# Reordering the load and modulation start of a fp32 transformer layer, and moving GpSimd's rotary and softmax work to VectorE and ScalarE

### What does this kernel compute?

```python
cond = jax.nn.silu(c)
mod = cond @ mod_w[i] + mod_b[i]
sh_m, sc_m, gt_m, sh_f, sc_f, gt_f = jnp.split(mod[:, None, :], 6, axis=-1)
h = rms_norm(x, norm_g[i, 0]) * (1.0 + sc_m) + sh_m
y = swa_sink_attention(h, swa_w_qkv[j], swa_w_o[j], swa_sinks[j], cos, sin)
x = x + gt_m * rms_norm(y, norm_g[i, 1])
h = rms_norm(x, norm_g[i, 2]) * (1.0 + sc_f) + sh_f
x = x + gt_f * rms_norm(swiglu(h, ffn_w_in[i], ffn_w_out[i]), norm_g[i, 3])

def swa_sink_attention(h, w_qkv, w_o, sinks, cos, sin):
    ...
    q = apply_rope(q, cos, sin) * (HEAD_DIM ** -0.5)
    k = apply_rope(k, cos, sin)
    ...
    p = jax.nn.softmax(jnp.concatenate([s, sink], axis=-1), axis=-1)[..., :-1]
    o = jnp.einsum('bnhgqk,bnkhd->bnqhgd', p.astype(v_band.dtype), v_band)
    return o.reshape(B, T, dq) @ w_o
```

### What was edited?

On the SyncE queue each chunk's three weight blocks are issued back to back, then the next chunk's eight shift and scale blocks (before, four of them followed each of the first two weight blocks). On TensorE `sums(0)` runs ahead of the transposes of x, `columns(0)` ahead of `sums(1)`, and in each chunk the sums and columns for the next one follow the three whole projections. VectorE computes x's mean square without the angles of the rotary tables ahead of it; the angles are computed in the first chunk, the tables finished in the second. The gains and modulation bias get a semaphore and an earlier place in their queue. VectorE takes both rotary products over from GpSimd, and ScalarE the normalisation of the other half of the heads; the reciprocal of the denominators comes ahead of the rotation in a step.

```diff
@@ -162,7 +162,7 @@
         acc_step = sem("acc_step")
         cz_zero, g_step, g_evac, reduced, mod_added = (
             sem(n) for n in ("cz_zero", "g_step", "g_evac", "reduced", "mod_added"))
-        cb_in = sem("cb_in")
+        cb_in, g_in = sem("cb_in"), sem("g_in")
         c_in, k_in, x_in, x1_in = sem("c_in"), sem("k_in"), sem("x_in"), sem("x1_in")
         consts = sem("consts")
         id_zero, id_done = sem("id_zero"), sem("id_done")
@@ -178,8 +178,8 @@
         qk_pe, qT_done, kT_done = sem("qk_pe"), sem("qT_done"), sem("kT_done")
         sc_pe, sc_read, rmax, m_ready, es_sum, es_done = (
             sem(n) for n in ("sc_pe", "sc_read", "rmax", "m_ready", "es_sum", "es_done"))
-        p_exp, den_sum, r_ready, p_act, p_pool = (
-            sem(n) for n in ("p_exp", "den_sum", "r_ready", "p_act", "p_pool"))
+        p_exp, den_sum, r_ready, p_act = (
+            sem(n) for n in ("p_exp", "den_sum", "r_ready", "p_act"))
         pt_pe, pt_act = sem("pt_pe"), sem("pt_act")
         pv_pe, oThi_done, oT_ready = sem("pv_pe"), sem("oThi_done"), sem("oT_ready")
         vc, diag_done, diag_pe, grow_done = sem("vc"), sem("diag_done"), sem("diag_pe"), sem("grow_done")
@@ -245,7 +245,8 @@
                 for e in range(3):
                     if 3 * c + e < 11:
                         load_first_w(3 * c + e)
-                    if c < 3 and e < 2:
+                if c < 3:
+                    for e in range(2):
                         for j in range(GP):
                             load_g(2 * c + 2 + e, j)
             for j in range(MPN):
@@ -336,7 +337,9 @@
 
             for b in range(HB):
                 act.dma_start(x0[:, b], x[b * P:(b + 1) * P, :]).then_inc(x_in, 16)
-            for dst, src in ((posi, pos), (freq, invf), (gcol, gT), (mbias, modbT), (sinkp, sinks)):
+            for dst, src in ((gcol, gT), (mbias, modbT)):
+                act.dma_start(dst[:], src).then_inc(g_in, 16)
+            for dst, src in ((posi, pos), (freq, invf), (sinkp, sinks)):
                 act.dma_start(dst[:], src).then_inc(k_in, 16)
             act.wait_ge(c_in, 16)
             act.wait_ge(cz_zero, 1)
@@ -350,14 +353,19 @@
                 act.wait_ge(xrs, b + 1)
                 A(x0[:, b], x0[:, b], ACT.Copy, scale=rstd[:, b:b + 1]).then_inc(xn, 1)
 
+            def sums_out(n):
+
+                act.wait_ge(g_step, GP * (n + 1))
+                if n >= 2:
+                    act.wait_ge(reduced, n - 1)
+                A(gacc[:, n % 2], ps[:, 6 + n % 2], ACT.Copy).then_inc(g_evac, 1)
+
+            sums_out(0)
             for b in range(HB):
                 for r in range(4):
                     act.wait_ge(xt, 4 * b + r + 1)
                     A(nT[:, 4 * r:4 * r + 4, b * P:(b + 1) * P],
                       ps[:, X_BANKS[4 * b + r]].rearrange("p (k t) -> p k t", t=P), ACT.Copy).then_inc(nT_done, 1)
-            act.wait_ge(setup, 12)
-            A(ropeC[:, :, 0:HALF], ropeC[:, :, 0:HALF], ACT.Sin).then_inc(sines, 1)
-            A(ropeS[:, :, HALF:], ropeS[:, :, HALF:], ACT.Sin).then_inc(sines, 1)
 
             def half_ready(sig, count, q, b):
 
@@ -367,17 +375,7 @@
                     act.wait_ge(pe_done, 4 * q + 4)
 
 
-            def sums_out(n):
-
-                act.wait_ge(g_step, GP * (n + 1))
-                if n >= 2:
-                    act.wait_ge(reduced, n - 1)
-                A(gacc[:, n % 2], ps[:, 6 + n % 2], ACT.Copy).then_inc(g_evac, 1)
-
-            sums_out(0)
             sums_out(1)
-            act.wait_ge(cb_in, 16)
-            A(cb[:, :], cb[:, :], ACT.Silu).then_inc(silu_c, 1)
             for c in range(4):
                 act.wait_ge(hf_done, c + 1)
                 A(hThi[:, 4 * c:4 * c + 4], nT[:, 4 * c:4 * c + 4], ACT.Copy).then_inc(hhi_done, 1)
@@ -386,6 +384,12 @@
                 if c < 3:
                     sums_out(2 * c + 2)
                     sums_out(2 * c + 3)
+                if c == 0:
+                    act.wait_ge(cb_in, 16)
+                    A(cb[:, :], cb[:, :], ACT.Silu).then_inc(silu_c, 1)
+                    act.wait_ge(setup, SETUP_ANGLES)
+                    A(ropeC[:, :, 0:HALF], ropeC[:, :, 0:HALF], ACT.Sin).then_inc(sines, 1)
+                    A(ropeS[:, :, HALF:], ropeS[:, :, HALF:], ACT.Sin).then_inc(sines, 1)
             for e, dst in enumerate((qs, vr, qs)):
 
                 for b in range(HB):
@@ -412,12 +416,13 @@
 
             def normalise(i):
 
-                act.wait_ge(r_ready, 2 * i + 2)
-                for b in range(HB):
-                    for h in range(4):
-                        s = s1[:, 1, h, CHUNK:] if b else s0[:, 1, h]
-                        p = A(s, s, ACT.Copy, scale=den[:, 1, b, h:h + 1])
-                    p.then_inc(p_act, 1)
+                for u in range(2):
+                    act.wait_ge(r_ready, 2 * i + u + 1)
+                    for b in range(HB):
+                        for h in range(4):
+                            s = s1[:, u, h, CHUNK:] if b else s0[:, u, h]
+                            p = A(s, s, ACT.Copy, scale=den[:, u, b, h:h + 1])
+                        p.then_inc(p_act, 1)
 
             def pT_out(i):
 
@@ -639,25 +644,6 @@
                 for j in js:
                     mod(n, j)
 
-            dve.wait_ge(k_in, 80)
-            link(V.tensor_copy(posf[:, :], posi[:, :]))
-            link(V.tensor_tensor(ropeS[:, :, HALF:], posf[:, :].unsqueeze(2).broadcast_to([P, HB, HALF]),
-                                 freq[:, :].unsqueeze(1).broadcast_to([P, HB, HALF]), ALU.mult))
-            link(V.tensor_scalar(sinkn[:, :], sinkp[:, :], -1.0, None, ALU.mult))
-
-            turns = ropeC[:, :, HALF:]
-            ang, angc = ropeS[:, :, HALF:], ropeC[:, :, 0:HALF]
-            link(V.tensor_scalar(angc, ang, 0.0, None, ALU.add))
-            for r, shift in ((ang, 0.0), (angc, 0.25)):
-                link(V.tensor_scalar(turns, r, 1.0 / (2.0 * 3.141592653589793), shift, ALU.mult, ALU.add))
-                link(V.tensor_scalar(turns, turns, ROUND, -ROUND, ALU.add, ALU.add))
-                for part in TWO_PI:
-                    link(V.scalar_tensor_tensor(r, turns, -part, r, ALU.mult, ALU.add))
-            link(V.tensor_scalar(angc, angc, 1.5707963267948966, PI_IN, ALU.add, ALU.min))
-            link(V.tensor_scalar(angc, angc, -PI_IN, None, ALU.max))
-            link(V.tensor_scalar(ang, ang, PI_IN, -PI_IN, ALU.min, ALU.max))
-            assert count[0] == SETUP_ANGLES
-
             dve.wait_ge(xsq, 2)
             V.tensor_scalar(stat[:, 12:14], ssq[:, :, 0], 1.0 / D, RMS_EPS, ALU.mult, ALU.add).then_inc(xms, 1)
 
@@ -685,20 +671,23 @@
             def rope_parts(n, half_count, dst):
 
                 dve.wait_ge(half_evac, half_count)
+                x4 = qs[:].rearrange("p b (h d) -> p b h d", d=HD)
+                t4 = rtmp[:].rearrange("p b (h d) -> p b h d", d=HD)
                 V.tensor_tensor(dst.rearrange("p b (h d) -> p b h d", d=HD),
                                 qs[:].rearrange("p b (h d) -> p b h d", d=HD),
                                 ropeC[:].unsqueeze(2).broadcast_to([P, HB, 8, HD]), ALU.mult).then_inc(rope_a, 1)
+                for a, b in ((0, HALF), (HALF, 0)):
+                    V.tensor_tensor(t4[:, :, :, a:a + HALF], x4[:, :, :, b:b + HALF],
+                                    ropeS[:, :, a:a + HALF].unsqueeze(2).broadcast_to([P, HB, 8, HALF]),
+                                    ALU.mult).then_inc(rope_b, 1)
                 yield
                 dve.wait_ge(rope_a, n + 1)
                 dve.wait_ge(rope_b, 2 * n + 2)
                 V.tensor_tensor(dst, dst, rtmp[:], ALU.add).then_inc(rope_c, 1)
                 yield
 
-            dve.wait_ge(sines, 2)
-            V.tensor_copy(ropeC[:, :, HALF:], ropeC[:, :, 0:HALF])
-            V.tensor_scalar(ropeS[:, :, 0:HALF], ropeS[:, :, HALF:], -1.0, None,
-                            ALU.mult).then_inc(tables, 1)
             dve.wait_ge(nT_done, 8)
+            dve.wait_ge(g_in, 32)
             for c in range(4):
                 modulate(c)
                 if c == 3:
@@ -707,6 +696,30 @@
                 h_lo(c)
                 for g in range(3 * c, 3 * c + (2 if c == 3 else 3)):
                     lo(g // 4, g % 4)
+                if c == 0:
+                    dve.wait_ge(k_in, 48)
+                    link(V.tensor_copy(posf[:, :], posi[:, :]))
+                    link(V.tensor_tensor(ropeS[:, :, HALF:], posf[:, :].unsqueeze(2).broadcast_to([P, HB, HALF]),
+                                         freq[:, :].unsqueeze(1).broadcast_to([P, HB, HALF]), ALU.mult))
+                    link(V.tensor_scalar(sinkn[:, :], sinkp[:, :], -1.0, None, ALU.mult))
+
+                    turns = ropeC[:, :, HALF:]
+                    ang, angc = ropeS[:, :, HALF:], ropeC[:, :, 0:HALF]
+                    link(V.tensor_scalar(angc, ang, 0.0, None, ALU.add))
+                    for r, shift in ((ang, 0.0), (angc, 0.25)):
```

(96 more changed lines are left out.)

### Where does the old version spend its time?

One profiled execution on the slowest core, in us unless ns is written; L12 is line 12 of the kernel. 1 busy time (PEld: TensorE's weight loads), 2 busy tenths in 40 slices (PEclk: granted clock), 3 DMA queues, 4 the chain that ended last, 5 costly groups with the idle time before them and its releaser, 6 DMA issues.

```text
span 1226.1 us, 13902 instructions
## 1 busy us (share of the span) xinstructions
PE 1089.2 (89%) x5032; PEld 874.6 (71%) x5032; DVE 705.4 (58%) x720; ACT 481.5 (39%) x577; POOL 82.7 (7%) x57
## 2 busy tenths in 40 slices
PE   0688888787769986999999999999999999999995
PEld 0455567566657765888788888888888888888884
DVE  1121279999987867476676644444444454444544
ACT  2421232653653443443343433343334434344343
POOL 0000013322311001000000000000000000000002
PEclk9798898798889998999999999999999999999998
DMA  6698777887779952587687755554545455555541
GB/s 278 283 401 329 288 296 246 287 313 267 259 262 365 345 207 77 198 294 277 252 303 278 265 181 190 189 197 177 205 174 199 148 200 198 180 203 191 188 168 68
DMA packets 50578, 288.96 MB, mean 236 GB/s; under 512 B 6384, under 2 KB 6384, under 8 KB 23792
## 3 DMA queue, kind: packets, MB, share of 16 engines
q1 hardware_dynamic: 49536, 286.29, 63.6%
q10 hardware_dynamic: 1008, 2.23, 0.5%
HBM read 286.40 MB, written 2.10 MB: 235 GB/s over the span
## 4 chain that ended last, share of the span: by engine, by line
PE 64%; DVE 15%; DMA 10%; ACT 5%; issue 4%; POOL 1%; ACTq 0%; SPq 0%; DVEq 0%; POOLq 0%
PE ps L1122 20%; PE ps L1123 20%; PE ps L1124 20%; DMA mraw<-in_mod_w 5%; DVE wlo L606 5%; DVE mraw L617 4%; DMA raw<-in_w_qkv 3%; ACT whi L334 2%; DMA sinkp<-in_sinks 2%; ACT s L405 1%; PE ps L1144 1%; PE ps L1154 1%; DVE hf L869 1%; DVE qr L688 1%; DMA mraw<-in_mod_h 1%
## 5 line engine op out<-in xcount | busy, mean ns | idle before, releaser
L606 DVE TENSOR_TENSOR wlo<-raw,whi 128x2048 fp32r<-128x2048 f32 x172 | 395.6, 2300 | 364.4 <-ACT whi L334 364.0
L1122 PE MATMUL ps<-whi,hThi 128*128 128x512 f32 x1248 | 499.3, 400 | 45.5 <-DVE wlo L606 35.4
L334 ACT ACTIVATE whi<-raw 128x2048 fp32r<-128x2048 f32 x172 | 329.0, 1913 | 493.9 <-PE ps L1124 422.7
L1123 PE MATMUL ps<-wlo,hThi 128*128 128x512 f32 x1248 | 493.6, 396 | 0.0
L1124 PE MATMUL ps<-whi,hTlo 128*128 128x512 f32 x1248 | 493.3, 395 | 0.0
L1122 PEld LDWEIGHTS ps<-whi,hThi 128*128 128x128 f32 x1248 | 239.6, 192 | 104.8 <-issue 44.5
L1124 PEld LDWEIGHTS ps<-whi,hTlo 128*128 128x128 f32 x1248 | 239.0, 192 | 51.2
L1123 PEld LDWEIGHTS ps<-wlo,hThi 128*128 128x128 f32 x1248 | 239.7, 192 | 48.7
L617 DVE CUSTOM_DVE_ANT_0 mraw<-mraw,cb,modT 128x1024 f32<-128x1024 f32 x64 | 88.3, 1395 | 22.8 <-DMA mraw<-in_mod_w 22.6
L617 DVE CUSTOM_DVE_ANT_0 mraw<-mraw,cb,mbias 128x1024 f32<-128x1024 f32 x64 | 83.6, 1322 | 16.5 <-DMA mraw<-in_mod_w 16.3
L1122 PE MATMUL ps<-whi,oThi 128*128 128x512 f32 x128 | 51.9, 405 | 6.2 <-DVE wlo L606 3.7
(11 more groups left out here) (141 smaller groups left out, 594.1 us busy)
## 6 DMA issues: line engine op xcount, KB each, us to landing
raw<-in_w_in SPq DMA_DIRECT2D x88, 1024.0 KB, 4.8
mraw<-in_mod_w SPq DMA_DIRECT2D x128, 512.0 KB, 6.2
raw<-in_w_out SPq DMA_DIRECT2D x44, 1024.0 KB, 4.8
raw<-in_w_qkv SPq DMA_DIRECT2D x24, 1024.0 KB, 9.8
graw<-in_mod_h SPq DMA_DIRECT2D x20, 1024.0 KB, 15.9
raw<-in_w_o SPq DMA_DIRECT2D x16, 1024.0 KB, 8.4
mraw<-in_mod_h SPq DMA_DIRECT2D x12, 1024.0 KB, 12.0
x<-in_x ACTq DMA_DIRECT2D x2, 1024.0 KB, 7.2
```

The source lines that it names most:

```text
L334: A(whi[:, s % 2], raw[:, s], ACT.Copy).then_inc(hi_done, 1)
L606: V.tensor_tensor(wlo[:, s % 2], raw[:, s], whi[:, s % 2].bitcast(F32), ALU.subtract).then_inc(lo_done, 1)
L1122: mm(dst, hi, whi[:, s % 2, n], start=start, stop=False)
L1123: mm(dst, hi, wlo[:, s % 2, n], start=False, stop=False)
```

### How long did it take before?

| What | Before |
|---|---|
| time, median of 3 runs | 1232.07 us |
| the profiled execution's own time | 1227.85 us |
| its span | 1226.1 us |
| TensorE busy | 1089.2 us, 89% |
| VectorE busy | 705.4 us, 58% |
| ScalarE busy | 481.5 us, 39% |
| GpSimd busy | 82.7 us, 7% |
| DMA read from HBM | 286.40 MB |
| 260 to 320 us: VectorE / TensorE / ScalarE busy | 58.46 / 49.86 / 35.07 us of 60 |
| first projection block, 59.32 to 67.03 us | 7.7 us |
| second projection block, 70.60 to 76.27 us | 5.7 us |
| share of the chain that ended last: TensorE, VectorE, DMA, ScalarE | 64%, 15%, 10%, 5% |

### What did the forecast say?

Up to 165.78 us a loop of hand-overs was taken as the bound, not one engine, and in attention VectorE; 8 us from the start plus 9 from attention made 17, less a little for new waits: 1216 us, range 1205 to 1228.

### What happened to the run time?

Faster: a run takes 1.3% less time than it did.

The changed kernel takes 1214.15 us (median of four runs, 1211.93 to 1215.49) where the kernel before took 1230.52 in the same session: ratio 0.9865, 95% interval 0.9839 to 0.9892, which is 16.6 us less (13.3 to 19.8). The profiled execution took 1215.49 us with a span of 1213.7.

The account below looks back on a forecast made before the run.

Parts of the forecast that it names:

- The early start: First chunk: sums run while x loads, eighth block lands near 28 us, first projection at 39 us, 20 us sooner.
- What the loop gives back: Chunk loop: columns and modulation no longer hide, the ring holds six of eight blocks, rounds about 39 instead of 35.5 us.
- 2 us that it added without a reason: Start of the last chunk: the 2 in 39 + 3 x 39 + 2 = 158 us.
- The attention term: Attention stage, VectorE the limit: 4.2 us lost per step, 1.3 taken over, 2.9 in each of three, about 9.
- a little: Whole kernel: a deduction for new waits from the 17 us sum, given no size of its own.
- The sum: Whole kernel: 8 + 9 = 17 us gained, less a little for new waits, giving 1216 us.
- the start term: Start up to the last chunk: it starts near 158 instead of 165.8 us, about 8 us gained.
- The way to a slower end: Chunk rounds of 44 us, last chunk at 173 us, VectorE only trades contention for work: 1239 us; chance of slower 0.08.

Follow-up runs that it names:

- The attention part alone: Kernel before with rotary products on VectorE, all normalisation on ScalarE, reciprocal ahead of the rotation: 1225.25 us, ratio 0.9952.

### Why was the prediction right in its sum and wrong in one of its terms?

**The main cause.** The kernel became 16.6 us faster (ratio 0.9865; 15.5 us when it was measured again), the larger part of it through its start: the first sums of shift and scale no longer wait behind the transposes of x. They begin at 11.19 instead of 38.14 us, free the ring of blocks, and the load stream, which had stood empty from 24 to 40 us, runs on to 52. The first projection starts at 39.26 instead of 59.32 us, and 7.9 of these 20.1 us are left when the fourth chunk starts (157.84 against 165.78). With the start change alone, GpSimd's work left where it was, the kernel was 8.6 us faster (ratio 0.993, 5.2 to 12.2 us). The attention part alone gave 5.9 us (ratio 0.9952, 3.8 to 8.1 us). Together that is 14.5 us, within the interval of the whole (13.3 to 19.8).

**The early start.** The prediction took the old trace's 12.7 us from the landing of the eighth block to the first projection, put that landing near 28 us, and forecast a first projection at 39 us. It came at 39.26: the sums of the last block began at 29.14, and 10.1 us passed from there. The step was right to 0.7 us in five traces with the new start (39.26 to 39.68); in a sixth, a second trace of the changed kernel, the last block came later and TensorE's clock was lower behind it, and the first projection came at 42.36.

**What the loop gives back.** The prediction said that a round (from one chunk's first projection to the next's) becomes nearly a repeat of the old start, 39 us (19.5 for the turn to the next chunk, 19 for three projections) instead of 35.5, because the sums and columns stand bare between the last projection and the next and the ring holds six of eight blocks, and that the fourth chunk starts near 158 us. The rounds took 41.2, 37.1 and 40.3 us, of which the turns took 22.5, 18.5 and 21.6 and the projections 18.5 to 18.7, and the fourth chunk came at 157.84. The forecast needed 2 us that it added without a reason; with them the size was right. The cause was right only in part: with the old order of the loop and the early sums kept, the rounds fell to 37.5, 36.8 and 37.5 us and the kernel took 1209.43 us (ratio 0.9803), so the new order costs 6.9 of the 12.1 us given back (4.9 to 7.8 by the five traces with the new order, whose rounds add up to 116.6 to 119.5). The other 5.2 are not explained: with the old order and the old start the three rounds took 106.5 us in one trace and 109.4 in another, so 3.0 of them may be scatter.

**The attention term failed.** The prediction took VectorE's time for the time of the stage: 4.2 us a step lost beside GpSimd, 1.3 taken over, 9 us gained in all. The first half was right. Beside GpSimd's products a modulation product took up to 2.48 us, without them 1.28, and VectorE's busy time in the attention stretch fell from 147.40 to 138.72 us. The stretch fell by 1.5 us only, from 154.8 to 153.3, and by 2.3 in a second trace of the same kernel. The rest became idle time of VectorE, 14.6 instead of 7.4 us. It waits because TensorE does: in the same step of the kernel before and the changed one, TensorE stands 2.41 and 3.42 us at the scores until VectorE has made the remainder of the attention output, and in the changed one it then runs the scores at the lower of its two clock levels (granted clock 0.51 instead of 1.00), 6.17 instead of 3.31 us; VectorE's next mask and weight remainder wait 1.19 and 2.69 us behind them. With that remainder moved ahead of some 3.7 us of other VectorE work the scores took 3.34 us in two of three steps and the stretch fell to 144.8 us; with the same move and GpSimd's work kept it stayed at 154.9. So beside GpSimd VectorE's time was the floor of the stage, as the prediction had it, and taking the contention away uncovered the next wait, 1.5 and 2.3 us below with the new start, 6.0 below with the attention part alone. The step that failed is the price of the new waits: the prediction counted VectorE's freed time as the stage's and took off only "a little" for them, 1 us by its sum, where in the trace they took 7.2 of the 8.7 us freed.

This contention is of the kind that the Trainium skill tells of in "SBUF — State Buffer", section "Who interferes with whom": a VectorE instruction with two SBUF inputs contends with a GpSimd instruction that reads SBUF, for one shared port pair. The trace agrees: the slowed operations, 2.48 against 1.28 us, read two SBUF tensors while GpSimd's products ran, and once those products are gone the same operation takes at most 1.42.

**The sum.** 1216 us was forecast and 1214.15 measured, since the start term held (8 forecast; 7.9 in the trace, 8.6 by the time). By single traces it is not so firm: the fourth chunk starts at 165.8 and 169.1 us with the old start and at 156.2 to 161.8 with the new one and the new loop. The attention term of 9 us shows as 1.5 and 2.3 us in two traces of the whole change, as 5.9 us when timed alone, and as 8 when the ratios of the whole change and of the start alone are compared. The two changed traces have the scores at the lower clock throughout in all three later steps, the one with the attention part alone only for a part of each. Which of these sizes most executions of the whole change have is left open; the intervals of the times, 1.8 to 4.5 thousandths to either side, cannot tell 2 from 6 us. Nor does the span's 12.4 us settle it: 3.3 of them lie in the SwiGLU stretch, whose code is the same and which took 748.2 us in this one trace and 750.3 to 751.8 in seven others. So that the sum came within 2 us is in part luck: in the trace the start and the attention stretch make 9.4 us of the 17 forecast.

**The way to a slower end.** The prediction feared rounds of 44 us, with TensorE's clock falling and the two late blocks queueing, and a VectorE that only trades contention for work. All of it came in a smaller size. In the first round the granted clock was 0.79 instead of 0.90 and the two late blocks were waited for 2.00 and 1.42 us, but the longest round of any trace was 41.8 us. VectorE traded most of its contention for waiting.

### What carries over to other kernels?

In this kernel, taking work off a saturated engine was worth the distance to the next wait and no more: before counting freed time as gain, follow the engine's next handover in the trace, and move what another engine waits for to the front of the freed one's order. A step that can start while data still load (here the first sums) can fill an idle stretch of the load stream, but count what the later rounds give back (here 12.1 of 20.1 us); a loop that puts its short reductions bare between long products pays for that in each round (here 6.9 us in three).

### What did the runs show of the hardware?

TensorE's clock fell at waits that look alike in length. In two steps of the kernel before, scores behind an idle time of 2.41 and 2.75 us ran at the full clock (3.31 us, granted clock 1.00). Behind 2.42 us, in the changed kernel with the remainder of the output made earlier, and behind 2.83 us, with the attention part alone, they ran partly at the lower one (4.92 and 4.95 us, 0.65 and 0.66), and behind 3.42 us, in the changed kernel, wholly (6.17 us, 0.51). In one step of the kernel with the start change alone they took 4.90 us (0.65) behind 1.83 us. The length of the wait alone does not decide. Where the clock fell, one microsecond more of waiting (3.42 against 2.41) went with nearly three more in the work behind it.
